# One hybrid decoder layer on one core: the first branch's keys and values projected per head, its scores as two stacked fp32r products

## The chip, the core and the metric

One NeuronCore of a Trainium2 chip. The metric is the time of one execution on the device in microseconds. Engines: PE (TensorE, matmul), ACT (ScalarE), DVE (VectorE), POOL (GpSimd), SP (SyncE, which issues most transfers).

## What is computed

One pre-norm layer for 512 tokens of width 1024: a token mixer of three attention branches, gates, an output projection, then a SwiGLU channel mixer and a final RMSNorm, all in float32. The change is in branch A, sparse attention over a compressed latent, with 8 heads of 64, a latent of 128 and the best 128 keys of each query:

```python
q_lat = jnp.einsum('bshd,hdc->bshc', a_q.reshape(B, S, A_HEADS, HEAD_DIM), w_uk[l])
kv_lat = rmsnorm(a_kv, g_kv[l])
...
logits = jnp.einsum('bqhc,bqkc->bqhk', ql, kv_sel) * ATTN_SCALE + bias
p = jax.nn.softmax(logits, axis=-1).astype(kv_sel.dtype)
return jnp.einsum('bqhk,bqkc->bqhc', p, kv_sel)
...
o_a = jnp.einsum('bshc,hce->bshe', o_lat, w_uv[l]).reshape(B, S, -1)
```

The kernel computes all keys up to the query's block and masks those not chosen, instead of gathering.

## The kernel before

The instructions of every engine are written out by hand, in their order; semaphores join the engines. Large projections are done in split precision: a weight chunk arrives in `w_raw`, ACT writes its rounded part `w_hi` (type fp32r), DVE the rest `w_lo`, and PE makes three fp32r products (hi hi, lo hi, hi lo; lines 862 to 864, for the values of branch B lines 1216 to 1218). Plain float32 operands make plain fp32 products.

The three attentions run as one software pipeline of 88 steps `v`: steps 0 to 31 are branch C, 32 to 63 branch A (8 heads of 4 query blocks; block i sees i+1 blocks of 128 keys), from 64 on branch B. At an even step below 64 PE begins the scores of two steps (line 1110 for A) and does a part of a projection (`dense_at`); at an odd step it transposes the probabilities of two earlier steps (line 1128); the value products (line 1157 for A) follow at the next even step. The chain of one step:

- PE writes the scores to one of two banks `s_ps`; DVE adds the table and takes the row's extreme (`shift`, line 2029), which frees the bank; POOL has made that table before, bias plus key mask (line 784).
- ACT takes the exponential and its sum (line 1580), DVE the reciprocal (line 2047), POOL scales the row (line 793).
- PE transposes it, ACT copies it out (line 1592), PE multiplies by the values into one of two banks `o_ps`.

In branch A the queries are absorbed: `latent_queries(h)` (line 1171) makes head h's 128-wide latent query from 64 rows of `aq_T` and `w_uk`, at steps 30 and 34 for one head, and 37, 45 and 53 for two. The scores are its product with the latent `kv_T` over 128 rows, the value products give the 128-wide latent output, which ACT copies to `olat` (line 1651), and `up_values(h)` (line 1177) turns it into the head's 64 output rows. ACT writes their hi part `oa_hi` (line 1597), DVE the lo part `oa_lo` (line 2038). These products, the dense tiles and later transposes take turns in two banks, `tile_ps`, in an order set by `attention_tiles()`; a tile's first product waits (`tile_start`) until the bank's last contents are copied out (semaphore `tile_out`).

SP's queue, in order: weight chunks (line 570), then for each of 12 heads the bias table (`tab`, line 642), which waits until the table two heads earlier has been used. Before the table of the third head, partial results of branch C go to memory and back in another layout (lines 639 and 641).

Of the kernel before, what the change touches and what calls it, by code (L numbers as in the profile page):

```python
# [17 lines left out]
F32 = mybir.dt.float32  # L18
F32R = mybir.dt.float32r
# [3 lines left out]
P = 128  # L23
# [104 lines left out]
def qlat_at(v):  # L128

    return {30: (0,), 34: (1,), 37: (2, 3), 45: (4, 5), 53: (6, 7)}.get(v, ())  # L130


def uv_after(p):

    return {37: 0, 41: 1, 45: 2, 50: 3, 54: 4, 58: 5, 62: 6, 64: 7}.get(p)
# [40 lines left out]
def attention_tiles():  # L176

    names = []
    for v in range(N_STEP):
        if len(qlat_at(v)) == 1:  # L180
            names.append(("qlat", qlat_at(v)[0]))
        if dense_at(v) is not None and 0 in dense_at(v)[1]:
            names.append(dense_at(v)[0])
        for p in products_at(v):
            if uv_after(p) is not None:
                names.append(("uv", uv_after(p)))
        if len(qlat_at(v)) == 2:
            names += [("qlat", h) for h in qlat_at(v)]
# [35 lines left out]
def hybrid_block(nc, a, out):  # L224
# [10 lines left out]
    with ctx:  # L235
# [50 lines left out]
        ob_hi = place("ob_hi", R + 49, [P, 4, S], F32R)  # L286
        ob_lo = place("ob_lo", R + 57, [P, 4, S], F32R)
# [8 lines left out]
        qlat = [place(f"qlat{b}", R + 117.25 + 2 * b, [P, S]) for b in range(2)]  # L296
        qlat.append(aq_T[:, 0, :])
# [13 lines left out]
        e_raw = place("e_raw", R + 49, [P, 4, HW])  # L311
        e_lo = place("e_lo", R + 49, [P, 4, HW], F32R)
        e_hi = place("e_hi", R + 57, [P, 4, HW], F32R)
# [6 lines left out]
        mg_hi = place("mg_hi", R + 69, [P, KT, S], F32R)  # L320
# [101 lines left out]
        olat_in = sem("olat_in")  # L422
# [3 lines left out]
        c_exp_made = sem("c_exp_made")  # L426
        lam_exped = sem("lam_exped")
# [30 lines left out]
        masked = sem("masked")  # L458
        recip_made = sem("recip_made")
# [13 lines left out]
        c_exped = sem("c_exped")  # L473
# [87 lines left out]
        def _(sp):  # L561
# [65 lines left out]
            load(20, [(KT, 0, cols(COL_Z, CW))])  # L627
            for n in range(A_H + B_H):
# [209 lines left out]
        def _(pe):  # L838
# [251 lines left out]
            def scores(k):  # L1090
# [1328 lines left out]
```

## Time and profile before

| | |
|---|---|
| median of 3 runs | 1000.14 us (998.85 to 1000.86) |
| span of the profiled execution, first to last instruction | 997.8 us |
| busy: PE, DVE, ACT, POOL | 982.7, 481.4, 379.0, 103.2 us |
| granted clock of PE, mean | 0.998 of full speed |
| branch A's steps on PE, 32 to 63 | 275.2 to 352.9 us of the span |

For the profiled execution the span is the only time recorded; the runs' times are of whole executions. A row's length on PE runs from its issue to its modelled end, and neighbours overlap; "x4" in a row in order of time merges four records of one line. Shapes: `128*64` is rows times columns of the stationary operand, `128x512` the moving one, and names behind the arrow are the moving operand, then the stationary one. A wait's row names who was waited for.

### The profile page before, as it was taken

To read this page: it belongs to the slowest core of one execution; us is meant where nothing else is said; L and a number is where in the kernel's file an instruction comes from. 1 tells how busy PE (TensorE), PEld (TensorE's weight loads), DVE (VectorE), ACT (ScalarE), POOL (GpSimd) and SP (SyncE) were. 2 spreads that over 40 slices of the span, in tenths; PEclk is the share of its full clock that TensorE was granted. 3 is DMA by queue.
4 is the path that set the end of the run, shared out by engine and by line. 5 is a ranking of instruction groups with operands and counts; after the bars stand their busy time and mean duration, and the time that the engine had idled before them with its cause. 6 is when DMAs were issued, how large, how long until landed. Compare 5 with 4: busy or idle time off the path is not lost.

```text
span 997.8 us, 12705 instructions
## 1 busy us (share of the span) xinstructions
PE 982.7 (98%) x4925; PEld 804.8 (81%) x4925; DVE 481.4 (48%) x827; ACT 379.0 (38%) x679; POOL 103.2 (10%) x137
## 2 busy tenths in 40 slices
PE   7999999999999999999999999999999999999997
PEld 4778888878878767788888888988888888888886
DVE  3764778832245445664655563634433433331324
ACT  5355332254566657542223233533223222221322
POOL 1500000000065612100000002000000000000401
PEclk9999999999999999999999999999999999999999
DMA  8742836212131201265556642123444334232312
GB/s 329 230 126 85 282 119 184 90 43 85 64 108 33 64 23 33 74 207 169 191 170 211 232 139 84 64 84 105 119 150 146 111 105 148 84 106 85 127 43 85
DMA packets 88163, 123.13 MB, mean 123 GB/s; under 512 B 4824, under 2 KB 69941, under 8 KB 87986
## 3 DMA queue, kind: packets, MB, share of 16 engines
q1 hardware_dynamic: 87442, 115.98, 35.6%
q0 software_dynamic: 528, 6.22, 2.1%
q8 instruction: 32, 0.52, 0.2%
q10 hardware_dynamic: 144, 0.26, 0.1%
q14 instruction: 17, 0.14, 0.0%
HBM read 119.77 MB, written 8.45 MB: 128 GB/s over the span
## 4 chain that ended last, share of the span: by engine, by line
PE 94%; issue 2%; POOL 1%; DMA 1%; ACT 1%; DVE 0%; SPq 0%; POOLq 0%; DVEq 0%
PE tile_ps L862 18%; PE tile_ps L864 18%; PE tile_ps L863 18%; PE t_ps L1128 2%; PE o_ps L1157 2%; PE s_ps L1110 2%; PE tile_ps L1309 1%; PE s_ps L1309 1%; PE t_ps L1309 1%; PE tile_ps L1311 1%; PE s_ps L1311 1%; PE t_ps L1311 1%; PE tile_ps L1310 1%; PE s_ps L1310 1%; PE t_ps L1310 1%
## 5 line engine op out<-in xcount | busy, mean ns | idle before, releaser
L862 PE MATMUL tile_ps<-h_hi,w_hi 128*128 128x512 f32 x736 | 291.0, 395 | 0.2 <-ACT z L1442 0.2
L863 PE MATMUL tile_ps<-h_lo,w_hi 128*128 128x512 f32 x736 | 286.8, 390 | 0.0
L864 PE MATMUL tile_ps<-h_hi,w_lo 128*128 128x512 f32 x736 | 286.7, 390 | 0.0
L1821 DVE TENSOR_TENSOR w_lo<-w_raw,w_hi 128x2048 fp32r<-128x2048 f32 (+3 forms) x60 | 130.7, 2179 | 154.2 <-ACT w_hi L1435 153.5
L862 PEld LDWEIGHTS tile_ps<-h_hi,w_hi 128*128 128x128 f32 x736 | 138.1, 188 | 36.2 <-issue 6.6
L864 PEld LDWEIGHTS tile_ps<-h_hi,w_lo 128*128 128x128 f32 x736 | 138.1, 188 | 29.2
L863 PEld LDWEIGHTS tile_ps<-h_lo,w_hi 128*128 128x128 f32 x736 | 138.2, 188 | 27.6 <-issue 0.2
L1435 ACT ACTIVATE w_hi<-w_raw 128x2048 fp32r<-128x2048 f32 (+3 forms) x60 | 107.3, 1788 | 39.9 <-DMA w_raw<-in_w_branch_c_dram 9.2
L1818 DVE TENSOR_TENSOR t_lo<-t_raw,t_hi 128x2048 fp32r<-128x2048 f32 (+1 forms) x15 | 32.8, 2184 | 85.6 <-ACT t_hi L1433 85.5
L1433 ACT ACTIVATE t_hi<-t_raw 128x2048 fp32r<-128x2048 f32 (+1 forms) x15 | 27.0, 1799 | 81.5 <-PE s_ps L1311 53.5
L1580 ACT ACTIVATE nl<-nl,cst 128x256 f32<-128x256 f32 (+3 forms) x81 | 42.8, 530 | 33.0 <-DVE cst L2029 32.7
L1768 ACT ACTIVATE f_hi<-f_t 128x512 f32 (+1 forms) x22 | 13.9, 633 | 88.3 <-DVE f_t L2326 88.3
L784 POOL TENSOR_TENSOR tm<-tab,score 128x256 f32<-128x256 f32 (+2 forms) x24 | 26.6, 1107 | 177.2 <-DVE cst L2029 177.2
L1762 ACT ACTIVATE silu_t<-tile_ps 128x512 f32<-128x512 f32 x22 | 13.1, 599 | 72.0 <-PE tile_ps L864 71.9
L2326 DVE TENSOR_TENSOR f_t<-tile_ps,silu_t 128x512 f32<-128x512 f32 x20 | 13.8, 692 | 54.7 <-PE tile_ps L864 54.7
L1592 ACT ACTIVATE pt<-t_ps 128x128 f32<-128x128 f32 (+2 forms) x80 | 29.6, 408 | 21.4 <-PE t_ps L1128 20.3
L819 POOL TENSOR_TENSOR x<-gated,x 128x512 f32<-128x512 f32 x4 | 5.1, 1295 | 297.2 <-DVE gated L2247 297.2
L2165 DVE SCALAR_TENSOR_TENSOR ada_sum<-ada,cst,ada_sum 128x1024 f32<-128x1024 f32 x21 | 26.9, 1283 | 0.7
L1975 DVE MAX8 cst<-score 128x8 f32<-128x256 f32 (+2 forms) x48 | 25.1, 552 | 1.4
L1983 DVE MATCH_REPLACE8 score<-cst,score 128x256 f32<-128x256 f32 (+2 forms) x48 | 25.8, 543 | 0.0
L1128 PE MATMUL t_ps<-ident,nl 128*128 128x128 f32 x160 | 24.4, 274 | 0.0
L807 POOL TENSOR_TENSOR x<-gated,x_res 128x512 f32<-128x512 f32 x4 | 5.1, 1291 | 184.4 <-DVE gated L2247 184.4
(404 smaller groups left out, 1680.8 us busy)
## 6 DMA issues: line engine op xcount, KB each, us to landing
w_raw<-in_w_in_dram SPq DMA_DIRECT2D x31, 1024.0 KB, 5.6
w_raw<-in_w_gate_up_dram SPq DMA_DIRECT2D x22, 1024.0 KB, 6.9
ada<-in_w_ada_dram SPq DMA_DIRECT2D x12, 1024.0 KB, 5.5
t_raw<-in_w_down_dram SPq DMA_DIRECT2D x10, 1024.0 KB, 5.0
row_copies<-row_flat POOLq DMA_DIRECT2D x1, 5632.0 KB, 20.9
ada<-in_w_ada_dram SPq DMA_DIRECT2D x8, 640.0 KB, 12.0
ada<-in_w_ada_dram SPq DMA_DIRECT2D x8, 512.0 KB, 4.2
ada<-in_w_ada_dram SPq DMA_DIRECT2D x8, 384.0 KB, 9.6
```

The lines of the kernel that those rows point to most:

```text
L862: pe.matmul(dst[0:mw, :], wh, x_hi[:, kx, :], start=start, stop=False)
L863: pe.matmul(dst[0:mw, :], wh, x_lo[:, kx, :], start=False, stop=False)
L864: mm = pe.matmul(dst[0:mw, :], wl, x_hi[:, kx, :], start=False, stop=stop)
L1128: mm = pe.transpose(t_ps[v % 2][:, j * P:(j + 1) * P], src[:, j * P:(j + 1) * P], ident[:])
L1309: pe.matmul(bank[:], x_hi[:, kx, blk], wh[:, kw, :], start=start, stop=False)
L1310: pe.matmul(bank[:], x_hi[:, kx, blk], wl[:, kw, :], start=False, stop=False)
L1311: mm = pe.matmul(bank[:], x_lo[:, kx, blk], wh[:, kw, :], start=False, stop=stop)
L1435: hi = nc.scalar.activation(w_hi[s][:, 0:kt, 0:n_cols], w_raw[s][:, 0:kt, 0:n_cols], ACT.Copy)
L1580: act.activation(b, b, ACT.Exp, bias=negmax[:, k:k + 1], scale=-1.0, accum_out=expsum[:, k:k + 1]).then_inc(exped, 1)
L1592: act.activation(pt[v % 2][:, 0:w], t_ps[v % 2][:, 0:w], ACT.Copy).then_inc(pt_ready, 1)
L1818: dve.tensor_tensor(t_lo[s][:, 0:wide, :], t_raw[s][:, 0:wide, :], t_hi[s][:, 0:wide, :].bitcast(F32), ALU.subtract).then_inc(w_split[s], 1)
L1821: dve.tensor_tensor(w_lo[s][:, 0:kt, 0:n_cols], w_raw[s][:, 0:kt, 0:n_cols], w_hi[s][:, 0:kt, 0:n_cols].bitcast(F32), ALU.subtract) \
```

## The change

Keys and values of branch A are made once per head pair from the latent, with the weights turned to fit, and queries are not absorbed.

- `latent_tile("ukt", n)`, steps 21 and 23: four transposes turn `w_uk` into `w_ukt`.
- `latent_tile("key", t)`, steps 26, 35, 43, 49: the keys of heads 2t and 2t+1 (64 rows each) in one plain fp32 product over 512 columns. For each head m of the pair ACT writes the hi part of its 64 rows into `ak_st` (fp32r), SP copies it to the other 64 rows (`keys_twice`), and DVE writes the lo part into `al_st`, whose other 64 rows are zero.
- `latent_tile("val", n)`, steps 29, 31, 32, 33: the values of all heads for one token block, into `va`.
- The query stack `aq_st` has a head's hi part in its own 64 rows (ACT, the two steps ahead of the key tile) and the lo part in the other 64 (DVE, a step later).
- Scores are `aq_st` times `ak_st` (hi hi and lo hi in one pass of 128 rows) plus `aq_st` times `al_st` (hi lo).
- The value products take a head pair's 128 columns of `va`; the head's own 64 rows of the result go straight to `oa_hi` (ACT) and `oa_lo` (DVE).
- Buffers move: `ob_hi`, `ob_lo` and the third output chunk go where branch B's queries and keys were, `mg_hi` where `ob` was.

```diff
-def qlat_at(v):
-    return {30: (0,), 34: (1,), 37: (2, 3), 45: (4, 5), 53: (6, 7)}.get(v, ())
...
+KEY_STEPS = (26, 35, 43, 49)
...
+    return {21: [("ukt", 0)], 23: [("ukt", 1)], 29: [("val", 0)], 31: [("val", 1)], 32: [("val", 2)],
+            33: [("val", 3)]}.get(v, [])
...
+            def keys_twice(t):
+
+                for m in range(2):
+                    d0, d1 = DH * m, DH - DH * m
+                    st = ak_st[pair_of(t)][m]
+                    sp.wait_ge(a_hi_made, 4 * t + m + 3)
+                    sp.dma_start(st[d1:d1 + DH, :].bitcast(F32), st[d0:d0 + DH, :].bitcast(F32)).then_inc(ak_twice, 16)
...
+                for t in {1: (0, 1), 4: (2,), 5: (3,)}.get(n, ()):
+                    keys_twice(t)
...
-                    h = (v - MIX_A) // 4
-                    if i == 0:
-                        wait_tile_out(pe, ATT_TILE["qlat", h])
-                    mm = pe.matmul(ps[:, 0:w], qlat[h % 3][:, i * P:(i + 1) * P], kv_T[:, 0:w], start=True, stop=True)
+                    t, m = (v - MIX_A) // 8, (v - MIX_A) // 4 % 2
+                    if i == 0 and m == 0:
+                        pe.wait_ge(a_lo_made, 3 * t + 3)
+                        wait_tile_out(pe, ATT_TILE["key", t])
+                        pe.wait_ge(ak_twice, 32 * t + 32)
+                    q_b = aq_st[pair_of(t)][m][:, i * P:(i + 1) * P]
+                    pe.matmul(ps[:, 0:w], q_b, ak_st[pair_of(t)][m][:, 0:w], start=True, stop=False)
+                    mm = pe.matmul(ps[:, 0:w], q_b, al_st[pair_of(t)][m][:, 0:w], start=False, stop=True)
...
-                        mm = pe.matmul(o[:, i * P:(i + 1) * P], kv_nat[:, j, :], p_j, **flags)
+                        mm = pe.matmul(o[:, i * P:(i + 1) * P], va[:, j, t * P:(t + 1) * P], p_j, **flags)
...
-                pe.matmul(tile_ps[b][:], w_uk[d0:d0 + DH, h // 2, :], aq_T[d0:d0 + DH, h // 2, :],
-                          start=True, stop=True).then_inc(tile_made[b], 1)
...
-                pe.matmul(tile_ps[b][0:DH, :], w_uv[:, h, :], olat[:], start=True, stop=True) \
-                    .then_inc(tile_made[b], 1)
+            def latent_tile(kind, n):
...
+                        mm = pe.transpose(tile_ps[b][:, t * P:(t + 1) * P], w_uk[:, 2 * n + t, :], ident[:])
...
+                    mm = pe.matmul(tile_ps[b][:], w_ukt[:, n * P:(n + 1) * P], kv_T[:], start=True, stop=True)
...
+                    mm = pe.matmul(tile_ps[b][:], kv_T[:, n * P:(n + 1) * P], w_uv[:].rearrange("p h e -> p (h e)"),
+                                   start=True, stop=True)
...
+                    act.activation(aq_st[pair_of(t)][m][rows, :], aq_T[rows, t, :], ACT.Copy).then_inc(a_hi_made, 1)
...
+                            act.activation(ak_st[pair_of(n)][m][rows, :], tile_ps[tl % 2][rows, :], ACT.Copy) \
+                                .then_inc(a_hi_made, 1)
...
-                        act.activation(olat[:], o_ps[g % 2][:], ACT.Copy).then_inc(olat_in, 1)
...
+                        act.activation(oa_hi[d0:d0 + DH, h // 2, :], o_ps[g % 2][d0:d0 + DH, :], ACT.Copy) \
+                            .then_inc(att_hi, 1)
...
+                dve.tensor_tensor(st[other, :], aq_T[own, t, :], st[own, :].bitcast(F32), ALU.subtract) \
+                    .then_inc(a_lo_made, 1)
...
+                    if t < 2:
+                        dve.memset(al_st[j][m][other, :].bitcast(F32), 0.0)
+                    ins = dve.tensor_tensor(al_st[j][m][own, :], tile_ps[tl % 2][own, :],
+                                            ak_st[j][m][own, :].bitcast(F32), ALU.subtract)
+                    ins.then_inc(tile_out[tl % 2] if m else a_lo_made, 1)
```

PE, steps 36 to 38, before (value products and transposes of head 0, the latent queries of heads 2 and 3, the scores of blocks 2 and 3 of head 1):

```order
L1157 MATMUL o_ps<-pt_116,kv_nat 128x128
L1157 MATMUL o_ps<-pt_117,kv_nat 128x128 x2
L1128 MATMUL t_ps<-ident,nl_113 128x128 x3
L1128 MATMUL t_ps<-ident,nl_114 128x128 x4
L1171 MATMUL tile_ps<-aq_T,w_uk_sb 128x512 x2
L1110 MATMUL s_ps<-kv_T,qlat_135 128x384
L1110 MATMUL s_ps<-kv_T,qlat_135 128x512
```

and with the change:

```order
L1194 MATMUL o_ps<-pt_116,va 128x128
L1194 MATMUL o_ps<-pt_117,va 128x128 x2
L1162 MATMUL t_ps<-ident,nl_113 128x128 x3
L1162 MATMUL t_ps<-ident,nl_114 128x128 x4
L1143 MATMUL s_ps<-ak_st_1_143,aq_st_1_137 128x384
L1144 MATMUL s_ps<-al_st_1_149,aq_st_1_137 128x384
L1143 MATMUL s_ps<-ak_st_1_143,aq_st_1_137 128x512
L1144 MATMUL s_ps<-al_st_1_149,aq_st_1_137 128x512
```

The latent queries are gone, and each block's score is two products instead of one; value products and transposes stay where they were.

DVE, steps 36 to 38, before (`w_lo` is a weight chunk's split, `nl` a score row, `cst` holds the small columns):

```order
L2029 ISA nl_112,cst<-s_ps,tm_133 128x256
L2029 ISA cst 128x1
L2047 RECIPROCAL cst<-cst 128x1 x2
L1821 TENSOR_TENSOR w_lo_56<-w_raw_52,w_hi_54 128x2048
L2029 ISA nl_113,cst<-s_ps,tm_132 128x384
L2029 ISA cst 128x1
L2029 ISA nl_114,cst<-s_ps,tm_133 128x512
L2029 ISA cst 128x1
```

and with the change:

```order
L2076 ISA nl_112,cst<-s_ps,tm_133 128x256
L2076 ISA cst 128x1
L2113 MEMSET al_st_0_150 64x512
L2114 TENSOR_TENSOR al_st_0_150<-tile_ps,ak_st_0_144 64x512
L2113 MEMSET al_st_1_151 64x512
L2114 TENSOR_TENSOR al_st_1_151<-tile_ps,ak_st_1_145 64x512
L2094 RECIPROCAL cst<-cst 128x1 x2
L1868 TENSOR_TENSOR w_lo_56<-w_raw_52,w_hi_54 128x2048
L2076 ISA nl_113,cst<-s_ps,tm_132 128x384
L2076 ISA cst 128x1
L2076 ISA nl_114,cst<-s_ps,tm_133 128x512
L2076 ISA cst 128x1
```

Two memsets and two key subtractions now stand between the shifts of step 36 and the reciprocals.

SP, around the table of the third head (`tab_128`, the second of its rows), with the change; the four `ak_st` rows are new, the rest stood in this order before:

```order
L670 DMA tab_128<-row_copies 128x512
L670 DMA tab_129<-row_copies 128x512
L654 DMA ak_st_0_142<-ak_st_0_142 64x512
L654 DMA ak_st_1_143<-ak_st_1_143 64x512
L654 DMA ak_st_0_144<-ak_st_0_144 64x512
L654 DMA ak_st_1_145<-ak_st_1_145 64x512
L667 DMA far_rows<-o_far 128x1056
L669 DMA o_far<-far_rows 128x4x264
L670 DMA tab_128<-row_copies 128x512
```

The copies of keys 0 and 1 stand ahead of the round trip of the far rows and of that table.

## Rows read from the trace of the kernel before

**Rows 1.** The page: busy us (share of the span) and instructions of PE.
```profile
PE 982.7 (98%) x4925; PEld 804.8 (81%) x4925; DVE 481.4 (48%) x827; ACT 379.0 (38%) x679; POOL 103.2 (10%) x137
```

**Rows 2.** Busy time by engine, 275.2 to 352.9 us: PE, PEld, DVE, ACT, POOL, clock, DMA.
```profile
275.20:352.90 77.70, 77.67 (x513) 61.72 (x511) 36.12 (x131) 49.38 (x130) 43.81 (x54) 1.00 0.22 69
```

**Rows 3.** PE's waits, 200 to 430 us: waited for, total us, times, longest.
```profile
PE s_ps L1113 <- DVE cst L2029: 0.4, 2, 0.2
```

**Rows 4.** PE in order of time: start us, length us, instruction, count.
```profile
276.72 0.61 PE L1128 MATMUL t_ps<-ident,nl 128*128 128x128 f32 x4
277.26 1.12 PE L1171 MATMUL tile_ps<-aq_T,w_uk_sb 64*128 64x512 f32 x2
...
280.04 0.28 PE L1217 MATMUL tile_ps<-w_lo,h_hi 128*128 128x256 f32 x1
...
284.61 0.83 PE L1157 MATMUL o_ps<-pt,kv_nat 128*128 128x128 f32 x6
285.28 0.93 PE L1128 MATMUL t_ps<-ident,nl 128*128 128x128 f32 x7
...
287.20 1.77 PE L1110 MATMUL s_ps<-kv_T,qlat 128*128 128x384 f32 x4
...
288.92 0.28 PE L1217 MATMUL tile_ps<-w_lo,h_hi 128*128 128x256 f32 x1
...
292.12 0.82 PE L1110 MATMUL s_ps<-kv_T,aq_T 128*128 128x128 f32 x4
...
292.90 0.28 PE L1217 MATMUL tile_ps<-w_lo,h_hi 128*128 128x256 f32 x1
...
294.08 0.28 PE L1218 MATMUL tile_ps<-w_hi,h_lo 128*128 128x256 f32 x1
294.29 1.07 PE L1177 MATMUL tile_ps<-olat,w_uv_sb 128*64 128x512 f32 x2
295.30 0.94 PE L1157 MATMUL o_ps<-pt,kv_nat 128*128 128x128 f32 x6
296.07 0.93 PE L1128 MATMUL t_ps<-ident,nl 128*128 128x128 f32 x7
296.83 1.67 PE L1110 MATMUL s_ps<-kv_T,aq_T 128*128 128x384 f32 x4
...
298.45 0.28 PE L1217 MATMUL tile_ps<-w_lo,h_hi 128*128 128x256 f32 x1
```

**Rows 5.** The indexer's scores on PE in order of time.
```profile
97.32 0.34 PE L1025 MATMUL s_ps<-ik_hi,iq_split 128*128 128x384 f32 x1
...
97.67 0.28 PE L1052 MATMUL tile_ps<-w_hi,h_hi 128*128 128x256 f32 x1
...
98.38 0.40 PE L1025 MATMUL t_ps<-ik_hi,iq_split 128*128 128x512 f32 x1
...
98.84 0.28 PE L1052 MATMUL tile_ps<-w_hi,h_hi 128*128 128x256 f32 x1
```

**Rows 6.** Groups of ACT and DVE, 268 to 370 us: busy us, mean ns, idle before.
```profile
L1651 ACT ACTIVATE olat<-o_ps 128x512 f32<-128x512 f32 x8 | 4.8, 594 | 7.3 <-PE o_ps L1157 7.3
...
L2038 DVE TENSOR_TENSOR oa_lo<-tile_ps,oa_hi 64x512 fp32r<-64x512 f32 x8 | 5.5, 684 | 18.1 <-ACT oa_hi L1597 18.1
```

**Rows 7.** DVE and POOL in order of time, around step 38.
```profile
285.74 2.47 DVE L1821 TENSOR_TENSOR w_lo<-w_raw,w_hi 128x2048 fp32r<-128x2048 f32 x1
286.04 2.41 POOL L793 TENSOR_SCALAR nl<-nl,cst 128x128 f32<-128x128 f32 x1
...
291.97 0.69 POOL L793 TENSOR_SCALAR nl<-nl,cst 128x512 f32<-128x512 f32 x1
...
296.88 0.41 POOL L793 TENSOR_SCALAR nl<-nl,cst 128x128 f32<-128x128 f32 x1 [2.84 <-DVE cst L2047]
```

**Rows 8.** SP's queue in order of time.
```profile
283.05 0.32 SPq L639 DMA_DIRECT2D far_rows<-o_far  x1
...
286.16 0.51 SPq L642 DMA_DIRECT2D tab<-row_copies  x1
```

More of the change, by code:

```diff
@@ L125, in index_steps, with latent_tiles_at, query_hi_at, head_done_at @@
     return range(4 * (t - 7), 4 * (t - 7) + 4) if t < 10 else range(12 + 3 * (t - 10), 15 + 3 * (t - 10))
-def qlat_at(v):
-    return {30: (0,), 34: (1,), 37: (2, 3), 45: (4, 5), 53: (6, 7)}.get(v, ())
-def uv_after(p):
-    return {37: 0, 41: 1, 45: 2, 50: 3, 54: 4, 58: 5, 62: 6, 64: 7}.get(p)
+KEY_STEPS = (26, 35, 43, 49)
+def latent_tiles_at(v):
+    if v in KEY_STEPS:
+        return [("key", KEY_STEPS.index(v))]
+    return {21: [("ukt", 0)], 23: [("ukt", 1)], 29: [("val", 0)], 31: [("val", 1)], 32: [("val", 2)],
+            33: [("val", 3)]}.get(v, [])
+def query_hi_at(v):
+    for t, v0 in enumerate(KEY_STEPS):
+        if v0 - 2 <= v < v0:
+            return t, v - v0 + 2
+    return None
+def head_done_at(v):
+    return (v - 38) // 4 if 38 <= v <= 66 and (v - 38) % 4 == 0 else None
 def ob_at(v):
@@ L179, in attention_tiles @@
     for v in range(N_STEP):
-        if len(qlat_at(v)) == 1:
-            names.append(("qlat", qlat_at(v)[0]))
         if dense_at(v) is not None and 0 in dense_at(v)[1]:
             names.append(dense_at(v)[0])
[L184 to L188, printed above, removed]
+        names += latent_tiles_at(v)
         if v in OC_STEPS:
@@ L1131, in times_values @@
             def times_values(v):
+                if v == MIX_A:
+                    for j in range(NBLK):
+                        wait_tile_out(pe, ATT_TILE["val", j])
                 if v == MIX_B:
@@ L1239, in _ @@
                     turn_values(3)
-                for p in products_at(v):
-                    if uv_after(p) is not None:
-                        up_values(uv_after(p))
+                for kind, n in latent_tiles_at(v):
+                    latent_tile(kind, n)
                 for t in transposes_at(v):
@@ L1490, in _ @@
             act.wait_ge(lam_dot, 1)
[L1491 removed]
+            act.activation(lam_e, lam_s, ACT.Exp).then_inc(small_exped, 1)
             def query_hi(t):
@@ L2047, in reciprocal, with query_lo_st, keys_lo @@
                     dve.reciprocal(recip[:, u:u + 1], expsum[:, u:u + 1]).then_inc(recip_made, 1)
+            def query_lo_st(t, m):
+                st = aq_st[pair_of(t)][m]
+                own, other = slice(DH * m, DH * m + DH), slice(DH - DH * m, P - DH * m)
+                dve.wait_ge(a_hi_made, 4 * t + m + 1)
+                dve.tensor_tensor(st[other, :], aq_T[own, t, :], st[own, :].bitcast(F32), ALU.subtract) \
+                    .then_inc(a_lo_made, 1)
+            def keys_lo(t):
+                j, tl = pair_of(t), ATT_TILE["key", t]
+                if t == 1:
+                    dve.wait_ge(o_made[1], 4)
+                dve.wait_ge(a_hi_made, 4 * t + 4)
+                for m in range(2):
+                    own, other = slice(DH * m, DH * m + DH), slice(DH - DH * m, P - DH * m)
+                    if t < 2:
[3 more added lines that the diff above has]
+                    ins.then_inc(tile_out[tl % 2] if m else a_lo_made, 1)
             n_split = 0
```

125 lines of the change are left out of this document (71 added, 54 removed).

## The prediction

> **What bounds the kernel now.** I read the page first. The matrix engine (PE) is busy for 982.7 of 997.8 us [rows 1], and in the stretch that the change rewrites, 275.2 to 352.9 us (the mixing steps 32 to 63), for 77.67 of 77.70 us at the full clock, 2.4 GHz, while ACT is busy for 49.4, POOL for 43.8 and DVE for 36.1 us [rows 2]. Then the waits: between 200 and 430 us PE's longest wait is 0.4 us in two pieces, and it stands in the second branch [rows 3]. So PE is the bound, nearly without a gap, and time that leaves PE leaves the kernel as long as the other three keep up.
>
> A matmul row's own length is no price here, because rows overlap (a dense product of 256 columns shows 0.28 us, but from 292.90 to 294.08 ten of them start, 0.12 apart). I take the distance from start to start, in PE's order of time [rows 4]. There a plain fp32 product is two records.
>
> **Removed from PE.**
> - Eight latent-query products in five places (one alone twice, two together three times). Transposes stand 0.11 apart (seven from 296.07 to 296.83). Four of them start at 276.72, so PE is free at 277.16 for the place at 277.26. Behind it come the scores of blocks 2 and 3 and one dense product, up to 280.04. Those scores take 298.45 - 296.83 - 0.12 = 1.50 us, so the place costs 280.04 - 0.12 - 1.50 - 277.16 = 1.26 us. For a pair (between the rows at 285.28 and 288.92) the same sum gives 288.92 - 1.62 - (285.28 + 0.77) = 1.25: two 64-row products cost what one does. Five places: 6.3 us.
> - Eight up-value products. For the one at 294.29 the last dense product starts at 294.08, so PE is free at 294.20. The six records of value products behind it take 0.67 us, as the six from 284.61 to 285.28 do, and the transposes start at 296.07, so that part began at 295.40. Each is 1.20 us, eight are 9.6 us.
> - Scores, per head: blocks 0 and 1 take 292.90 - 292.12 - 0.12 = 0.66 us, blocks 2 and 3 take 1.50 (all [rows 4]). Eight heads: 17.3 us.
>
> **Added to PE.**
> - The stacked scores: two one-record fp32r products for each block. The indexer's scores are built the same way: two records over 384 columns take 97.67 - 97.32 = 0.35 us, over 512 columns 98.84 - 98.38 = 0.46, over 256 columns as the dense ones, 0.24 [rows 4, 5]. For 128 columns nothing is shown. A lower end is half the 256-column price, 0.12 for two; an upper end is what a 128-column record takes in the value products, 0.11 each [rows 4], so 0.22. I take the upper end, since a record has its own weight load and those rows carry the same 128-column load. A head: 0.22 + 0.24 + 0.35 + 0.46 = 1.27 us, eight 10.2 us.
> - Four key and four value tiles, plain fp32 over 512 columns on the full array. 384 and 512 columns together are 1.50 us, so 512 are 0.86; eight are 6.9 us. Four transposes of the up-key weights at 0.11: 0.4 us.
> - The probabilities' transposes and the value products keep number and shape (the new value operand is 128 wide too, half of the result is unused): 0.
>
> PE's sum: 10.2 + 6.9 + 0.4 - 6.3 - 9.6 - 17.3 = -15.7 us.
>
> The Trainium skill ("TensorE: Matmul & The Clock Gate", section "Back-to-back issue gap") gives N/2.4 + 2.5 ns from one matmul to the next, so by that page eight heads of stacked scores are an estimated 8.7 us instead of 10.2 and the sum would be 1.5 us lower. The 0.23 us for 512 columns here differs from its 0.216, and the row decides.
>
> **What the cover costs.** The rewritten stretch on PE shrinks by 15.1 us (four of the places, six up-values and all scores go, three keys and two value tiles come), to 62.6 us of 77.7. ACT loses 20 copies of about 0.59 us (latent queries, latents, the hi parts) and gains 21 of the same length (hi parts, query stacks, keys twice, two values): about 50 us, 80%. DVE loses 6 subtractions of 0.68 and gains 19 and two memsets: about 45.5 us, 73%. POOL has the same work, 43.8 us, 70% [rows 2, 6]. None is full, so I cost their sum at nothing, but their order can still hold PE up.
>
> The closest chain is scores, shift (DVE), exponential (ACT), normalise (POOL), transpose (PE). For blocks 2 and 3 of the second head the scores start at 287.20 and the last normalise is done at 291.97 + 0.69 = 292.66, though a 2.47 us weight split on DVE stood ahead of the shift; PE asks for it at 296.07 + 0.33 = 296.40 [rows 4, 7]. That is 3.7 us of slack, and PE's way there loses 0.69 (scores 1.50 to 0.81), 0.20 (0.66 to 0.46) and the up-value's 1.20, 2.1 us. 1.6 us are left, and at that place (step 36) DVE gets two memsets and two key subtractions that wait for ACT's two key copies, with the weight split behind them and the next shifts behind that. I expect PE to stand there, and at the like place of step 53, for some tenths.
>
> Tiles are handed over closer too: the second weight transpose (step 23), the value tile of step 31, the key tile of step 49 come right after a dense tile in the same bank ends, with products of about 0.9 us as the only cover for a copy of up to 0.59 us; the first of the third group's transposes (step 51) waits for DVE's key subtraction. I put 0.1 to 0.4 us on each. Together 1.2 us; the ends are 0 and 0.3 us at each of the 16 step pairs, 5 us.
>
> SP: the copies of keys 1 stand ahead of the far rows' round trip and of the table of the third head. Before, the store was issued at 283.05 and the table at 286.16 [rows 8], 3.1 us later, while that head's scores came at 292.12. Now the store goes about 10 us after step 32 begins (key tile of step 35 plus two copies) instead of 7.9, and those scores come after 15.2 instead of 16.9 us (less two places and 1.8 of scores, plus three tiles). Some 2 us for the table to land still fit; if late, DVE's shift waits first, and PE only two steps later. Cost 0.
>
> So -15.7 + 1.2 = -14.5 us: a span of 983.3 where the profile has 997.8. The median of the runs, 1000.14, stands 2.3 us above that span, and I keep that: **985.6 us**.
>
> **Rivals.**
> - *The other engines hold PE at each pair of steps*, 988 to 993 us. For it: ACT has three value and key evacuations, two query copies and a weight part within steps 32 to 35; and POOL is slowed by DVE. A normalise over 128 columns took 2.41 us while DVE made a weight split from two SBUF operands, and 0.41 us at 296.88 [rows 7]. The new query subtractions have two SBUF operands also. Price: 0.3 us a pair, 5 us in all: 990.4. Against: each takes 0.68, not 2.47 us, and POOL at 43.8 + 6 x 0.68 = 48 us of 62.6 has room. The Trainium skill ("GPSIMD Engine Reference", section "1. Specifications") has POOL's SBUF interfaces shared with DVE for two SBUF inputs; the pair of rows agrees.
> - *The cheap end*, 982 to 983.5: 128-column fp32r records at half price (-0.8) and no waits (-1.2).
> - *The stacked products run at plain fp32's pace* (the change doesn't deliver its single pass). Then a head's scores are 4.3 us, not 1.27, 24 us more: 1009.8, slower. It decides from 3.2 us a head on, where all gain is gone. Against: the indexer's identical pair of instructions has one record per product [rows 5].
> - *Nothing measurable*: the chain of probabilities is 0.9 us late at every pair, 14 us. It would need all of the slack gone everywhere, not at the two weight splits.
>
> **Chances.** Forecast (983.5 to 988) 0.70; other engines 0.20; cheap end 0.06; plain pace 0.02; nothing measurable 0.02. A measurement here can tell 0.2%, 2 us. Range: 983.0 (near the cheap end) to 991.0 (the rival at 0.3 us a pair). Faster 0.95, same 0.02, slower 0.03.
>
> **What would show it.** In the changed profile: the score lines as 64 records at 0.23 us distance for 512 columns and the 128-column ones 0.11 apart; no 64-row or 64-column 512-wide records in these steps; PE from the first score of head 0 to the first of the second branch in 62.6 to 64 us; PE's waits in it near 1 us, with DVE (key subtraction, step 51) and POOL (steps 39 to 41) as releasers. Wrong if that stretch is over 66 us, if PE waits for SP's key copies, or if the rest of the kernel grows.

## The result: 991.4 us, and the profile after

The changed kernel takes 991.43 us (median of four runs, 990.91 to 992.28), the kernel before 999.72 beside it: a ratio of 0.9914, 95% interval 0.9902 to 0.9926. (Below, brackets behind a time give the interval of this ratio.) It is 8.3 us faster, where 14.5 were forecast. The range was 983.0 to 991.0, so the time lies 0.4 us outside it. The profiled execution took 990.91 us with a span of 989.1.

I marked four places in both traces (first score of the third branch, of the first, of the second, first product of the output stage) and took the distances:

| stretch, us | before | after | difference | forecast |
|---|---|---|---|---|
| up to the third branch's scores | 199.5 | 199.8 | +0.3 | 0 |
| third branch | 75.7 | 77.9 | +2.2 | +1.8 |
| first branch (rewritten) | 77.7 | 68.8 | -8.9 | -15.1, and 1.2 of waits |
| second branch | 70.9 | 68.6 | -2.3 | -2.4 |
| the rest | 574.0 | 573.9 | 0 | 0 |

The forecast column counts three key or value tiles and the four weight transposes, less one latent query, into the third branch, and takes two up-values out of the second. Everything missing is in the first branch. The profile page's busy line, which answers to [rows 1], and the windows of the three branches, which answer to [rows 2] (columns as there):

```profile
PE 970.6 (98%) x4913; PEld 804.0 (81%) x4913; DVE 495.3 (50%) x847; ACT 380.5 (38%) x685; POOL 105.1 (11%) x137
```

```profile
199.80:277.70 77.90, 77.90 (x463) 62.21 (x463) 27.41 (x81) 42.32 (x114) 0.73 (x1) 1.00 0.21 65
277.70:346.60 68.90, 64.88 (x500) 59.29 (x498) 45.88 (x144) 49.29 (x132) 46.59 (x55) 1.00 0.30 90
346.60:415.10 68.50, 68.12 (x384) 51.98 (x384) 38.16 (x125) 41.60 (x131) 13.87 (x20) 1.00 0.14 43
```

In the first branch PE was busy for 77.67 of 77.70 us; now it is in 64.88 of 68.90. A busy record also covers part of a short wait (records overlap), so I summed the delays in PE's start distances too, each distance less what the same pair of instructions takes where nobody waits: 5.7 us of waits. (The wait rows count only full idleness and so come out shorter: 1.35 us idle is 1.58 us of delay.) Without them the stretch is 68.8 - 5.7 = 63.1 us, and 62.6 were counted. DVE was forecast at 45.5 us and has 45.9, ACT about 50 and has 49.3, POOL 43.8 to 48 and has 46.6. The terms of work are right; the cover is not. PE's waits from 200 to 430 us, which answer to [rows 3]:

```profile
PE t_ps L1162 <- POOL nl L823: 2.3, 4, 1.4
PE tile_ps L1224 <- DVE al_st L2114: 1.3, 1, 1.3
PE s_ps L1147 <- DVE cst L2076: 0.4, 2, 0.2
PE tile_ps L1256 <- ACT bv L1476: 0.3, 1, 0.3
```

The first line is new: four times, and 2.3 us in all, transposes wait for POOL's normalised probabilities. The longest is at step 39. PE, DVE and POOL in order of time there; these answer to [rows 4] and [rows 7]:

```profile
291.46 1.73 PE L1194 MATMUL o_ps<-pt,va 128*128 128x128 f32 x14
293.09 0.33 PE L1162 MATMUL t_ps<-ident,nl 128*128 128x128 f32 x1
294.78 0.33 PE L1162 MATMUL t_ps<-ident,nl 128*128 128x128 f32 x1 [1.35 <-POOL nl L823]
```

```profile
287.32 0.43 DVE L2076 CUSTOM_DVE_ANT_0 nl<-s_ps,tm 128x256 f32<-128x256 f32 x1 [0.96 <-issue]
287.92 0.48 DVE L2113 MEMSET al_st<- 64x512 f32 x1 [0.16 <-issue]
288.42 0.68 DVE L2114 TENSOR_TENSOR al_st<-tile_ps,ak_st 64x512 fp32r<-64x512 f32 x1
289.16 0.48 DVE L2113 MEMSET al_st<- 64x512 f32 x1
289.65 0.70 DVE L2114 TENSOR_TENSOR al_st<-tile_ps,ak_st 64x512 fp32r<-64x512 f32 x1
290.38 0.23 DVE L2094 RECIPROCAL cst<-cst 128x1 f32<-128x1 f32 x2
290.52 2.27 DVE L1868 TENSOR_TENSOR w_lo<-w_raw,w_hi 128x2048 fp32r<-128x2048 f32 x1
```

```profile
290.64 2.39 POOL L823 TENSOR_SCALAR nl<-nl,cst 128x128 f32<-128x128 f32 x1 [1.80 <-DVE cst L2094]
293.00 1.26 POOL L814 TENSOR_TENSOR tm<-tab,score 128x512 f32<-128x512 f32 x1
294.25 0.47 POOL L823 TENSOR_SCALAR nl<-nl,cst 128x256 f32<-128x256 f32 x1
```

Read it from the end. PE wants the second transpose at 293.20, 0.11 behind the first, and the 256-column normalise ends at 294.72. That one stands behind a mask sum (1.26) and behind the 128-column normalise, which takes 2.39 us because it starts 0.12 us after DVE's weight split. And it starts so late, after 1.80 us of idling, because the reciprocal it needs stands behind two memsets and two key subtractions on DVE, new work of 2.4 us. In the trace before the same chain was

```profile
284.56 0.42 DVE L2029 CUSTOM_DVE_ANT_0 nl<-s_ps,tm 128x256 f32<-128x256 f32 x1 [1.26 <-issue]
286.04 2.41 POOL L793 TENSOR_SCALAR nl<-nl,cst 128x128 f32<-128x128 f32 x1
288.42 1.29 POOL L784 TENSOR_TENSOR tm<-tab,score 128x512 f32<-128x512 f32 x1
289.69 0.48 POOL L793 TENSOR_SCALAR nl<-nl,cst 128x256 f32<-128x256 f32 x1
...
291.79 0.49 PE L1128 MATMUL t_ps<-ident,nl 128*128 128x128 f32 x3
```

(a shift of DVE, POOL's rows, then PE's), done at 290.17 when PE asked at 291.90. So this pair of blocks had 1.73 us of slack with the blocked normalise already in it. Two things spend it, both measured from the shift of block 1. PE's way to its question shrank from 291.90 - 284.56 = 7.34 us to 293.20 - 287.32 = 5.88, by 1.46. POOL's start moved from 286.04 - 284.56 = 1.48 us behind the shift to 290.64 - 287.32 = 3.32, by 1.84. And 1.73 - 1.46 - 1.84 = -1.57 us is the wait of 1.58 (delay from 293.20 to 294.78). The prediction had worked the slack out for the other pair of that head, blocks 2 and 3, where it was 3.7 us.

The other waits over 0.3 us are at 311.0 (0.40), 315.5 (0.47) and 321.1 (0.57) for POOL, at 317.4 (0.52) for ACT's evacuation of a dense tile, and at 322.8 (1.42) the transposes of the third branch's first output tile, whose bank waits for the last key rest. (A rest is a lo part made on DVE: the value less its rounded hi part.)

### The profile page after: what moved, and what is told of

Same layout as the page of the kernel before. It is cut to its first block, busy times and chain, and to the rows that moved or that the text cites. A ratio compares the mean times of both kernels' runs of the same rounds, so it can differ in the third digit from the quotient of the medians.

```text
span 989.1 us, 12708 instructions
## 1 busy us (share of the span) xinstructions
PE 970.6 (98%) x4913; PEld 804.0 (81%) x4913; DVE 495.3 (50%) x847; ACT 380.5 (38%) x685; POOL 105.1 (11%) x137
## 4 chain that ended last, share of the span: by engine, by line
PE 89%; issue 4%; POOL 3%; DVE 1%; DMA 1%; ACT 1%; SPq 0%; POOLq 0%; DVEq 0%; ACTq 0%
PE tile_ps L892 19%; PE tile_ps L894 18%; PE tile_ps L893 18%; POOL tm L814 1%; PE t_ps L1162 1%; PE s_ps L1344 1%; PE t_ps L1344 1%; PE tile_ps L1343 1%; PE s_ps L1343 1%; PE t_ps L1343 1%; PE tile_ps L1345 1%; PE tile_ps L1344 1%; PE s_ps L1345 1%; PE t_ps L1345 1%; PE s_ps L1147 1%
## 5 line engine op out<-in xcount | busy, mean ns | idle before, releaser
L1162 PEld LDWEIGHTS t_ps<-ident,nl 128*128 128x128 f32 x160 | 19.0, 144 | 9.5 <-issue 4.0
```

The source lines that it names most:

```text
L1162: mm = pe.transpose(t_ps[v % 2][:, j * P:(j + 1) * P], src[:, j * P:(j + 1) * P], ident[:])
```

## Experiments

Three readings were held against each other. A: each wait is a hand-over of its own; move that one and its time is gained. B: DVE's and POOL's order through steps 36 to 53 is late as a whole, so a wait that is taken away comes back further on. C: a form of B that names the cause, DVE's added work in the crowded steps and the slowing of POOL beside it. The stretch below is always first score of the first branch to first score of the second; I have one profile of each kernel for it. The third branch, which stands before it and which no edit touches, takes 77.90 to 77.95 us in all of them; whole times of one kernel differ by up to 2.7 us, and in the profiles the part ahead of the third branch alone by 2.0. So differences of the stretch say more than those of the time. How far the first branch itself varies between executions of one kernel is not shown. "Waits" is the sum of delays in PE's starts, as above. Without its waits the first branch takes 62.9 to 63.3 us in every profile in which the third branch's tiles stay in it and the clock stays full.

**One output tile moved.** Its transposes need no key tile's bank in step 55.

```
-OC_STEPS = (51, 57)
+OC_STEPS = (55, 57)
```

> The changed kernel with the first transposed tile of branch C made at step 55 instead of 51. Against the kernel before, the changed kernel saves 8.7 us of span, where the counts on PE say 15.7. Theory A (PE stands at named places because DVE reaches one instruction too late there): the 1.25 us idle that the page of waits puts on DVE's key subtraction goes, and PE's branch A stretch falls from 68.8 us by 1.2 to 1.5 us; the other stalls stay as they are. Theory B (POOL and DVE as a whole are the pace, so a stall removed in one place comes back in the next): the stretch falls by less than 0.5 us.

991.35 us, ratio 0.9914 (0.9898 to 0.9931), stretch 69.6. The wait of 1.42 us is gone. In its place the one for ACT's dense tile is 1.25 instead of 0.52, new ones of 0.89 us (ACT's copy of transposed probabilities) and 0.46 follow, and one for POOL is 0.55 instead of 0.26. A falls: nothing is gained, and the stretch is 0.8 us longer, which neither reading had.

**The weight split moved four steps back**, from step 37 to 41.

```
-    return {2: 15, 10: 16, 18: 17, 26: 18, MIX_A + 5: 19, MIX_A + 21: 20, ...
+    return {2: 15, 10: 16, 18: 17, 26: 18, MIX_A + 9: 19, MIX_A + 21: 20, ...
```

> The changed kernel with the 2.3 us weight split on DVE moved from step 37, right behind the key subtractions, to step 41. Theory A: the longest stall (1.58 us before the transposes of step 39) goes, with at most 0.3 us coming up around step 43: the stretch falls by 1.2 to 1.6 us. Theory B (the split costs what it costs wherever it stands, since POOL stops beside it): the stall moves with it, and the stretch falls by 0 to 0.4 us.

994.11 us (0.9923 to 0.9956), worse than the change itself; stretch 72.0. The first wait shrinks to 0.78, and 1.63 us stand in step 43, 0.63 before it and 1.25 behind: the block goes where the split goes. Of the 3.2 us more, 1.5 are waits and 1.7 are the clock, to which the last section comes back. Both readings had forecast a shorter stretch, and even without the clock it is longer.

**The query rests with one operand**, so that DVE reads one tensor in SBUF for each instead of two. The subtraction is left out.

```
-                dve.tensor_tensor(st[other, :], aq_T[own, t, :], st[own, :].bitcast(F32), ALU.subtract) \
+                dve.tensor_copy(st[other, :], aq_T[own, t, :]) \
```

> The changed kernel with the query stacks' lo part replaced by a plain copy of the queries on DVE: it leaves out the subtraction, so the scores miss that part; count and size of the instructions stay, but each has one SBUF operand instead of two. Theory A: queries are no cause by themselves; POOL's rows beside them shorten, the stretch falls by 0 to 0.4 us. Theory C (POOL is held by DVE's instructions with two SBUF operands, and that is what spends the slack): POOL's scalings beside the copies fall from about 1.15 to 0.70 us, and the stalls of 0.4 and 0.5 us around 311 and 315.5 us go: the stretch falls by 0.8 us or more.

989.71 us, ratio 0.9898 (0.9881 to 0.9914); stretch 67.6, 1.2 less. Two of POOL's waits go (311.0 and 321.1), the rest stay. The groups of DVE for these six instructions, of the changed kernel and of this one, and of POOL's normalises, again in that order:

```profile
L2101 DVE TENSOR_TENSOR aq_st<-aq_T,aq_st 64x512 fp32r<-64x512 f32 x6 | 5.4, 904 | 0.8 <-ACT aq_st L1670 0.6
```

```profile
L2101 DVE CAST aq_st<-aq_T 64x512 fp32r<-64x512 f32 x6 | 3.6, 592 | 0.8 <-ACT aq_st L1670 0.6
```

```profile
L823 POOL TENSOR_SCALAR nl<-nl,cst 128x128 f32<-128x128 f32 (+3 forms) x32 | 21.3, 664 | 17.1 <-DVE cst L2094 17.1
```

```profile
L823 POOL TENSOR_SCALAR nl<-nl,cst 128x128 f32<-128x128 f32 (+3 forms) x32 | 20.3, 635 | 16.7 <-DVE cst L2094 16.7
```

They save 1.8 us on DVE and 1.0 on POOL: 1.2 us on PE, C's number. Whether fewer operands or simply the shorter instruction did it, this run can't tell: a free cast takes 0.42 us where a free subtraction takes 0.69. The subtraction's mean is 904 ns, not the 0.68 us that it was costed at, since two of the six are held up beside POOL (1.18 and 1.50 us) and the free ones are not (0.69).

**The memsets earlier**, in step 35.

```
+                if v == 35:
+                    dve.wait_ge(o_made[1], 4)
+                    for m in range(2):
+                        dve.memset(al_st[1][m][DH - DH * m:P - DH * m, :].bitcast(F32), 0.0)
...
-                    if t < 2:
+                    if t < 1:
                         dve.memset(al_st[j][m][other, :].bitcast(F32), 0.0)
```

> The changed kernel with the two memsets of the second pair's key stack moved from step 36, in front of the key subtractions, to step 35. Theory A: the key subtractions, the reciprocals and the split behind them come up to 0.96 us earlier, and so does the end of the longest stall: the stretch falls by 0.5 to 0.9 us. Theory B: under 0.3 us.

991.38 us (0.9895 to 0.9928), stretch 69.5. The wait of 1.58 us becomes 0.72 and 0.46, and the ones at 311.7 and 318.6 grow to 0.60 and 1.25: the waits sum to 6.1 us, 0.4 more than before the edit, and the stretch is 0.7 longer. Nothing is gained, as B has it; that it grows, B had not.

**The third branch's mixing moved** from steps 45 to 48 to 56 to 59, and its tiles with it.

```
-OC_STEPS = (51, 57)
+OC_STEPS = (61, 63)
...
-                if 45 <= v < 45 + NBLK:
-                    b = v - 45
+                if 56 <= v < 56 + NBLK:
+                    b = v - 56
```

> The two-operand mixing of the first part's outputs on VectorE leaves steps 45 to 48 for steps 56 to 59, and its two output tiles leave steps 51 and 57 for 61 and 63. Theory C (VectorE's extra instructions and the slowing of GpSimd beside two-operand ones fill the order of steps 44 to 52; lifting them there lets the whole chain of shifts, masks and normalisations catch up): the branch's stretch falls from 68.8 us by the stalls of steps 47 to 51, 0.47 + 0.57 + 1.42 less what comes back late, to about 66.9; time 989.5. Theory B (VectorE and GpSimd are at their own bound over the whole stretch, so a stall only moves): the stalls come back in steps 57 to 62 and the time is 991.4 within 0.5. Theory A (each named hand-over is separate): minus 1.4, 990.0, with the one of 1.42 us alone gone.

989.14 us, ratio 0.9895 (0.9879 to 0.9912), stretch 66.7: 2.1 us less. The wait at step 39 is what it was, 1.58; all between steps 47 and 51 are gone, and 0.45 and 0.75 us come in the late steps. This is C's number. The mixing is still done within the stretch, and DVE is busy for 45.8 us as before (45.88), POOL for 46.0 instead of 46.6: it is the place of the work that costs, not its amount.

**The tiles alone moved**, to 61 and 63, with the mixing left where it is: the half of the last edit that does not touch DVE in steps 45 to 48.

```
-OC_STEPS = (51, 57)
+OC_STEPS = (61, 63)
```

> The other half of the run with the late mixing: the mixing stays in steps 45 to 48, only its two output tiles go from steps 51 and 57 to 61 and 63. Theory C (the mixing's time on VectorE, and GpSimd slowed beside it, is what holds TensorE): the waits of steps 47 to 50 stay, the one of 1.42 us goes and comes back at ScalarE's evacuations as in the run with the tile in step 55; stretch 68.6 to 69.8 us, time 991.0 to 992.0. If the places of the tiles did it (theory A), the stretch falls to the 66.7 us of the run with the late mixing, time 989.2.

990.77 us (0.9896 to 0.9929), stretch 69.1. No gain in the stretch; PE's waits from 270 to 349 us are

```profile
PE t_ps L1162 <- POOL nl L823: 2.2, 4, 1.4
PE tile_ps L1256 <- ACT bv L1476: 1.1, 1, 1.1
PE o_ps L1194 <- ACT pt L1626: 0.7, 1, 0.7
```

So the tiles' places did not give the 2.1 us of the run before; with the tiles at 61 and 63 in both, the mixing's place alone makes 69.1 or 66.7 us. It is four times (0.42 + 0.42 + 0.53 us) of DVE, between the two key rests of step 44 and the query rests of steps 48 and 49.

**The weight rest as a plain copy.** The lo part of the chunk of step 37 is cast from one operand; the subtraction is left out.

```
+                if v == MIX_A + 5:
+                    s, k = use(19)
+                    dve.wait_ge(w_hi_made[s], k + 1)
+                    dve.tensor_copy(w_lo[s][:], w_raw[s][:, :, 0:CW]).then_inc(w_split[s], 1)
+                elif v < MIX_B and lo_at(v) is not None:
-                if v < MIX_B and lo_at(v) is not None:
```

> The lo part of the weight chunk of step 37 is a plain copy (one SBUF operand) in place of the subtraction of two; the subtraction is left out. Theory C: GpSimd's normalisation of 128 columns beside it goes from 2.39 us to about 0.45, the stall of 1.58 us in step 39 falls to under 0.5, stretch 67.3, time 989.8. Theory B (VectorE's own order is late, whoever GpSimd is slowed by): the stall is set by the memsets and key rests ahead of it as well, and keeps over 1 us; time 990.9 or more.

991.07 us (0.9900 to 0.9933), stretch 68.6, 0.2 less: B's time, though the wait itself falls nearly as far as C had it. DVE, then POOL:

```profile
289.15 1.21 DVE L2128 CAST w_lo<-w_raw 128x2048 fp32r<-128x2048 f32 x1
```

```profile
289.27 1.32 POOL L823 TENSOR_SCALAR nl<-nl,cst 128x128 f32<-128x128 f32 x1 [1.80 <-DVE cst L2094]
```

The first wait falls to 0.54, but 0.28, 0.26 and 0.17 more come back within 18 us. And one thing of C is wrong: beside a cast with a single SBUF operand the normalise still takes as long as the cast, 1.32 us, where 0.41 [rows 7] is its own time. It is not the number of operands alone that blocks POOL.

**DVE relieved of all of it.** Both weight rests copy 8 columns, the query rests are casts, the mixing takes 16 of 256 columns, the memsets stand in step 35. So the lo parts of two weight chunks, of the queries, and most of the mixing are left out.

```
+                    dve.tensor_copy(w_lo[s][:, 0:1, 0:8], w_raw[s][:, 0:1, 0:8]).then_inc(w_split[s], 1)
...
-                dve.tensor_tensor(st[other, :], aq_T[own, t, :], st[own, :].bitcast(F32), ALU.subtract) \
+                dve.tensor_copy(st[other, :], aq_T[own, t, :]) \
...
-                    for g, o in enumerate((o_near[:, b, :], o_far[:, b, 0:CW])):
+                    for g, o in enumerate((o_near[:, b, 0:16], o_far[:, b, 0:16])):
...
-                    dve.tensor_tensor(o_near[:, b, :], o_near[:, b, :], o_far[:, b, 0:CW], ALU.add) \
+                    dve.tensor_tensor(o_near[:, b, 0:16], o_near[:, b, 0:16], o_far[:, b, 0:16], ALU.add) \
```

> All that VectorE does in this stretch with two operands in SBUF is left out or made small: both weight rests (8 columns are copied), the rests of the queries (copied whole instead), the mixing and its sum (16 columns of 256); the memsets for the second pair stand in step 35. If the price of TensorE's own work was right and only the cover failed, the stretch falls to 62.6 to 64.0 us and the time to 985 to 987. If something else than VectorE and GpSimd holds TensorE (ScalarE's copies, its own price), the stretch stays at 66 or more, and ScalarE ends the waits that are left.

986.37 us, ratio 0.9868 (0.9851 to 0.9884), stretch 65.2, the forecast's time within 0.8 us.

```profile
276.70:341.90 65.20, 63.78 (x499) 59.20 (x498) 38.45 (x144) 49.34 (x132) 40.35 (x55) 1.00 0.31 95
```

With 7.4 us less of DVE and 6.2 less of POOL, PE's waits fall from 5.7 to 2.2 us, and 65.2 - 2.2 = 63.0 us is PE's own work once more. ACT was not touched, and one wait of 0.28 us for it is left. The stretch lies 1.2 us over the 62.6 to 64.0 expected: even so lightened, one wait of 1.0 us for POOL and one of 0.6 for the last key rest remain.

**Nothing left out, DVE's work spread.** The late mixing, the memsets in step 35, the weight rest in two halves (steps 37 and 39), the two rests of each key tile in separate steps.

```
+                if v in (MIX_A + 5, MIX_A + 7):
+                    s, k = use(19)
+                    q = slice(0, 4) if v == MIX_A + 5 else slice(4, KT)
+                    dve.wait_ge(w_hi_made[s], k + 1)
+                    ins = dve.tensor_tensor(w_lo[s][:, q, :], w_raw[s][:, q, :], w_hi[s][:, q, :].bitcast(F32),
+                                            ALU.subtract)
...
-                    keys_lo(KEY_STEPS.index(v - 1))
+                    keys_lo(KEY_STEPS.index(v - 1), (0,))
+                if v - 3 in KEY_STEPS:
+                    keys_lo(KEY_STEPS.index(v - 3), (1,))
```

> Nothing left out: the late mixing, the weight rest of step 37 in two halves in steps 37 and 39, the memsets of the second pair in step 35, the two rests of each key tile in separate steps. Theory C: GpSimd is blocked for at most 1.2 us at a time, no wait over 0.8 us is left, stretch 65.5, time 988.0. Theory B: the same sum of VectorE's work is only spread, stretch 68.3 or more, time 990.9 to 991.9.

988.80 us, ratio 0.9886 (0.9869 to 0.9902), stretch 66.4. B is out, but C's 65.5 was too much: the stretch is 0.3 us shorter than with the late mixing alone, one profile each, and the two kernels' times overlap (987.45 to 989.40 and 987.77 to 989.58).

**The spread alone**, with the mixing back in steps 45 to 48 (and the last key's second rest in step 51). The lines marked are against the run just shown.

```
-OC_STEPS = (61, 63)
+OC_STEPS = (51, 57)
...
-                if 56 <= v < 56 + NBLK:
-                    b = v - 56
+                if 45 <= v < 45 + NBLK:
+                    b = v - 45
```

> The halved weight rest, the memsets in step 35 and the key rests in separate steps, with the mixing left in steps 45 to 48 and its tiles in 51 and 57. The run with all of it had 66.4 us in the stretch, the one with the late mixing alone 66.7, the changed kernel 68.8. If the two parts are separate (theory A), this one has 68.5. If the mixing is what the freed time was lost to (theory C), it has 68.3 to 69.5 with waits for POOL and ScalarE in steps 44 to 52, and 990.9 to 991.9 us.

990.35 us (0.9892 to 0.9922), stretch 69.1, with these waits:

```profile
PE tile_ps L1224 <- DVE al_st L2112: 1.7, 1, 1.7
PE tile_ps L1256 <- ACT bv L1476: 1.1, 1, 1.1
PE s_ps L1143 <- DVE al_st L2112: 0.9, 2, 0.7
PE t_ps L1162 <- POOL nl L823: 0.5, 2, 0.3
```

The waits for POOL are down from 2.3 to 0.5 us, and the sum has not fallen: key rests and ACT's tile took their place. The stretch is within C's range; the time is 0.6 us below it, and where C had waits for POOL and ACT in steps 44 to 52, the longest is for DVE's key rest. The gains of the parts don't add up: spreading gives 0.3 us with the mixing moved and -0.3 with it in steps 45 to 48, both too small for single profiles to settle.

**The mixing in steps 60 to 63**, its tiles in 65 and 67, all else, and what the lines are marked against, as in the spread with late mixing.

```
-OC_STEPS = (61, 63)
+OC_STEPS = (65, 67)
...
-                if 56 <= v < 56 + NBLK:
+                if 60 <= v < 60 + NBLK:
```

> As the run with the halved weight rest and the mixing in steps 56 to 59, but with the mixing in steps 60 to 63 and its output tiles in steps 65 and 67, in the second branch. Theory C (what is left is POOL's normalisation beside the two-operand mixing, 0.75 us in step 59 or so): that stall goes or falls behind step 63, stretch 65.6 to 66.0 us against 66.4, time 988.0 to 988.5, and the second branch stays at 68.6. Theory B (the sum of VectorE's work decides, and in the second branch VectorE has its own chain): the second branch grows by what the first gains, time 988.8 or more.

988.16 us, ratio 0.9886 (0.9871 to 0.9901): the shortest median of a kernel that computes everything, though not set apart from the spread with late mixing, whose ratio is 0.9886 too. The first stretch is 63.9, but the two tiles now lie in the second, which is 70.5 instead of 68.6: 134.4 together, against 135.0 for the spread with late mixing, 135.3 for the late mixing and 137.4 for the change as it stood. The two tiles' own transposes are 0.9 us of the 1.9 that the second branch grew by, which neither expectation had; the other 1.0 is of the kind that B forecast. The time is C's by its median, but its interval holds B's 988.8 as well, and neither of C's two stretches was met. The run decides nothing between them. PE's window and waits of the first branch, where the start distances still sum to 1.8 us:

```profile
276.60:340.50 63.90, 63.40 (x492) 58.37 (x489) 43.67 (x137) 47.89 (x128) 44.90 (x53) 1.00 0.31 92
```

```profile
PE s_ps L1143 <- DVE al_st L2112: 0.2, 1, 0.2
PE s_ps L1147 <- DVE cst L2076: 0.2, 1, 0.2
```

**More load on DVE.** Four of the query rests made twice, the copy going into rows that are written over later.

```
+                if t in (1, 2):
+                    x = oa_lo[other, 4 - t, :]
+                    dve.tensor_tensor(x, aq_T[own, t, :], st[own, :].bitcast(F32), ALU.subtract)
```

> Four more two-operand subtractions on VectorE (the query rests of groups 2 and 3 once more, into rows that are written over later), in steps 34, 35, 42 and 43: about 2.8 us of VectorE's time, and as much slowing of POOL at most. Theory B and C (in the changed kernel the order of VectorE and POOL is at its bound there): the stretch grows by 1.5 to 3.5 us, to 70.3 to 72.3, time 993 to 995. If there is slack and the waits are separate hand-overs (theory A): within 0.5 of 68.8, 991.4 within 0.6.

991.87 us (0.9908 to 0.9935); the stretch is 71.4, 2.6 more. DVE is 2.9 us busier. Waits account for only some 0.9 us of the 2.6; the other 1.7 are the clock again. The stretch is inside the bound of B and C only by that: without it 69.7 us are left, between the readings, and the time is A's. The two don't belong together either: the profiled execution is the slowest of five (992.69 us, mean clock 0.996), one more has 0.997 and 992.35, and the other three have 0.999 and 991.58 to 991.87. By waits alone the dose gives 0.3 us of PE per us of DVE, less than the 0.5 (3.5 us for 7.4) of the lightened run. The late mixing, with the same DVE time and 2.1 us less, says more plainly that where the work lies counts for more than how much it is.

## Why the prediction was right or wrong

- **PE as the bound, and its price list: right.** The stretch without its waits is 63.1 us (62.6 counted), and 63.0 when DVE is relieved. The third branch is 0.4 us over the count, the second on it.
- **Stacked scores: somewhat too low.** Blocks 0 and 1 take 0.54 us and blocks 2 and 3 0.89, where 0.46 and 0.81 were counted; eight heads 11.4 us instead of 10.2. The first product of a block takes longer than the second: 0.14 and 0.11 us at 128 columns, 0.17 and 0.12 at 256, 0.26 and 0.17 at 384; at 512 both take 0.23. Part comes back in front of them: seven transposes take 0.69 us (297.62 to 298.31), before 0.76 [rows 4]. In the stretch 0.5 us is left of it. The upper end for a 128-column record, 0.11, was right:

```profile
298.31 0.42 PE L1143 MATMUL s_ps<-ak_st,aq_st 128*128 128x384 f32 x1
298.57 0.33 PE L1144 MATMUL s_ps<-al_st,aq_st 128*128 128x384 f32 x1
298.74 0.40 PE L1143 MATMUL s_ps<-ak_st,aq_st 128*128 128x512 f32 x1
298.97 0.39 PE L1144 MATMUL s_ps<-al_st,aq_st 128*128 128x512 f32 x1
299.20 0.28 PE L1256 MATMUL tile_ps<-w_hi,h_hi 128*128 128x256 f32 x1
```

  By the start-to-start rule of the Trainium skill ("TensorE: Matmul & The Clock Gate", section "Back-to-back issue gap") eight heads would have been an estimated 8.7 us; the rows have it the other way. The section calls that rule the isolated gap, which under-counts small products in a stream with weight loads, and the prediction left this out.
- **The cover: this is the step that failed.** It was put at 1.2 us, with ends of 0 and 5; it measured 5.7. The slack was worked out on one chain, blocks 2 and 3 of the second head, and came to 3.7 us there. The chain of blocks 0 and 1 of the same head had 1.7, could be read from the same trace, and had POOL's blocked normalise in it; less 1.46 and 1.84 us, as shown above, it gives the wait. The prediction's own sign of being wrong, a stretch over 66 us, came true with 68.8. The places named in advance (POOL behind the weight split, the tile of step 51) are where the two longest waits stand, with 1.58 and 1.42 us instead of some tenths.
- **DVE's mixing in steps 45 to 48 was in DVE's busy time, but in no chain and no list.** The prediction looked at engines by share of the stretch (73% for DVE) and at new instructions; work that was there before and now shares its steps with them costs 2.1 us by where it stands. No other single move took back as much.
- **The rival "other engines hold PE" had the size, 5 us and 990.4 us, and about the mechanism.** It had 0.20 as a chance. Its point was added up wrongly: PE's work alone gives 1000.14 - 15.7 = 984.4, so 5 us in all would be 989.4, and 990.4 has the forecast's own 1.2 us in it besides. The waits are not 0.3 us at each of 16 pairs: they stand in nine places, six of which hold 5.0 of the 5.7 us. The range ended at 991.0, 0.6 us above that rival's point value, though the rival itself was given 988 to 993, and that put the time outside.
- **POOL blocked by DVE: right, and too narrow.** It was argued from a split with two SBUF operands. A cast with one blocks POOL too, as measured above. The Trainium skill ("SBUF — State Buffer", section "Who interferes with whom") lists casts among the operations that can take the ports that DVE shares with POOL, and says that whichever comes second stands still; the 1.32 us agree, and so do the query rests of 1.18 and 1.50 us that stood behind POOL.
- **SP: right.** PE never waits for the key copies. They are issued at 286.92 and the table of the third head at 291.56, 4.6 us later.
- **Plain fp32 pace, nothing measurable, cheap end:** none of the three. The scores are one record for each product.

What stays open: the 2.2 us of waits in the lightened run, and how much of the mixing's 2.1 us is DVE's lateness and how much POOL's slowing. No run changed one and left the other.

## What to carry over

When work leaves a full engine and goes to three half-empty ones, do the slack sum for every chain that feeds the full engine, and start with the one that already has a slow link; share of the stretch says little. List what else stands in the steps that get the new work, old instructions too, and try moving those first. A single wait that is taken away tells nothing until its neighbours have been read again.

## What the hardware showed that was not expected

In two runs PE's granted clock fell to the lower of its two levels in the middle of the first branch. Busy time by engine in stretches of 2 us, for the kernel with the split moved to step 41 and the one with the doubled query rests:

```profile
322.00:324.00 2.00, 0.95 (x7) 0.48 (x5) 1.57 (x4) 1.00 (x5) 0.72 (x2) 1.00 0.32 75
324.00:326.00 2.00, 1.53 (x12) 1.53 (x13) 1.11 (x4) 1.96 (x3) 1.30 (x3) 0.91 0.49 131
326.00:328.00 2.00, 2.00 (x12) 2.00 (x10) 1.55 (x7) 2.00 (x7) 1.34 (x2) 0.50 0.00 0
328.00:330.00 2.00, 2.00 (x14) 2.00 (x14) 1.68 (x3) 1.04 (x4) 2.00 (x3) 0.73 0.00 0
```

```profile
322.00:324.00 2.00, 0.75 (x8) 0.61 (x7) 1.53 (x6) 1.94 (x4) 0.38 (x1) 1.00 0.41 104
324.00:326.00 2.00, 2.00 (x14) 2.00 (x13) 1.52 (x5) 1.98 (x5) 1.58 (x3) 0.66 0.07 27
326.00:328.00 2.00, 2.00 (x11) 2.00 (x11) 1.26 (x7) 1.56 (x6) 1.75 (x3) 0.50 0.00 0
328.00:330.00 2.00, 2.00 (x16) 1.91 (x15) 2.00 (x2) 1.03 (x2) 2.00 (x1) 0.98 0.00 0
```

In the first of them the clock column goes 1.00, 0.91, 0.50, 0.73: 1.2 GHz in the middle, and dense products of 256 columns start 0.21 us apart instead of 0.12. One less the clock, times 2 us, summed over the rows, gives an estimated 1.7 us lost in each. Both times PE had stood still for 1.25 us (until 319.2 and 318.1) and for 1.42 (until 324.5 and 323.4) shortly before. But the kernel with the early memsets stood for the same 1.25 us (until 318.6) and 1.42 (until 323.9), as far apart, and kept its full clock:

```profile
322.00:324.00 2.00, 0.50 (x3) 0.26 (x4) 1.94 (x6) 1.40 (x3) 0.19 (x1) 1.00 0.45 85
324.00:326.00 2.00, 2.00 (x18) 2.00 (x19) 1.11 (x4) 1.96 (x6) 1.83 (x3) 1.00 0.28 106
326.00:328.00 2.00, 2.00 (x20) 2.00 (x19) 1.25 (x8) 2.00 (x8) 1.35 (x3) 1.00 0.00 0
```

So did the spread run, with 1.25 and then 1.87 us in the same place. And the five executions of the doubled query rests differ, as shown above: two have a lower mean clock than the other three.

So such a pair of waits can be followed by a fall that costs 1.7 us more, and need not be, even in one and the same kernel; what decides it was not settled here. The Trainium skill ("TensorE: Matmul & The Clock Gate", "What's actually happening") has the clock set by how busy PE has been lately. That both falls stand right behind waits agrees; the runs that kept their clock show that these waits alone do not settle it.
